# Bfloat16 transposes of modulated rows in a hybrid decoder layer

## The diff under test

For tiles 3 to 7, VectorE multiplies each block of rows by its own factor and by (1 + scale) times the gain as a row in float32, GpSimd adds the shift as a row and rounds to bfloat16 (`sb_hrow`, in the place of the rows), TensorE turns the result by bfloat16 transposes, two transpose groups to a bank, and ScalarE only copies to `sb_hT`. Tiles 0 to 2 keep the float32 way. The scale and shift columns go to DRAM by a store of ScalarE's queue and come back as rows, broadcast to 128 partitions. The building of the first convolution taps moves on GpSimd from tile 2 to tile 7. The semaphores of four constant loads become one, counted to 64, and pairs of the weight casts share one; these last edits, and the bank and SBUF bookkeeping, are left out where "..." stands.

```diff
@@ -56,10 +56,15 @@
 P1_CASTS = {1: 2, 2: 2, 3: 1, 4: 1}
 P2_CASTS = (0, 1, 3, 4, 5)
 P3_CASTS = 3
+FIRST_ROWS = 3
 
 STREAM = stream_order()
 SLOT = [(0, 2, 3, 1)[n % 4] for n in range(len(STREAM))]
 STREAM_AT = {p: n for n, p in enumerate(STREAM)}
+
+
+def cast_of(k):
+    return k // 2 if k < 4 else k - 2
 
...
@@ -109,8 +114,10 @@
         o += [("gate", i, j) for j in range(4)] + [("val", i, j) for j in range(4)]
         o += [("gate", i, j) for j in range(4, 8)]
         for j in range(4, 8):
-            if i < NT - 1:
+            if i + 1 < FIRST_ROWS:
                 o += [("tr", i + 1, 2 * j - 8), ("tr", i + 1, 2 * j - 7)]
+            elif i + 1 < NT:
+                o += [("tr", i + 1, j - 4)]
             o += [("val", i, j)]
     for g in range(8):
         for t in range(8):
@@ -157,7 +164,7 @@
     if kind == "row":
         return ("act_row", n + 1)
     if kind == "tr":
-        return h_ready(i, n)
+        return h_ready(i, n if i < FIRST_ROWS else 2 * n + 1)
     if kind == "conv":
         return ("act_conv", 16 * i + 2 * n + 2)
...
@@ -206,6 +214,7 @@
         ada_st = [at("ada%d" % k, 8 * KB * k, [128, 2048], F32) for k in range(8)]
         s_all = at("s", 64 * KB, [128, 8, 32, 128], BF16)
         xn = [at("xn%d" % k, (96 + 4 * k) * KB, [128, 1024], F32) for k in range(8)]
+        hrow = [at("hrow%d" % k, (96 + 4 * k) * KB, [128, 1024], BF16) for k in range(8)]
         glu_all = at("glu_all", 64 * KB, [128, 4, 8, T], BF16)
         gluw = [glu_all[:, k, :, :] for k in range(4)]
...
@@ -326,6 +338,18 @@
                     last = pe.transpose(out=b[:, u * 128:(u + 1) * 128],
                                         in_=xn[4 * (i % 2) + u][:, kc * 128:(kc + 1) * 128], identity=ident32)
                 last.then_inc(sem["pe_tr"], 1)
+
+            def row_transposes(i, pair):
+                b = take("tr", i, pair).ap().bitcast(BF16)
+                on.wait_ge("dve_init", 4)
+                on.wait_ge("pool_hrow", 4 * (i - FIRST_ROWS + 1))
+                for half in range(2):
+                    kc = 2 * pair + half
+                    for u in range(4):
+                        last = pe.transpose(out=b[:, half * 512 + u * 128:half * 512 + (u + 1) * 128],
+                                            in_=hrow[4 * (i % 2) + u][:, kc * 128:(kc + 1) * 128],
+                                            identity=identb[:, :])
+                    last.then_inc(sem["pe_tr"], 1)
 
             def in_proj(kind, i, n, w):
                 b = take(kind, i, n)
@@ -449,9 +473,11 @@
                 for j in range(4, 8):
                     in_proj("gate", i, j, gluw[2])
                 for j in range(4, 8):
-                    if i < NT - 1:
+                    if i + 1 < FIRST_ROWS:
                         transposes(i + 1, 2 * j - 8)
                         transposes(i + 1, 2 * j - 7)
+                    elif i + 1 < NT:
+                        row_transposes(i + 1, j - 4)
                     in_proj("val", i, j, gluw[3])
 
             for g in range(8):
@@ -527,6 +553,14 @@
                                bias=shift_col[:, kc:kc + 1],
                                scale=a_col[:, kc:kc + 1]).then_inc(sem["act_hT"], 1)
 
+            def h_pair(i, pair):
+                on.wait_ge("pe_tr", 8 * i + 2 * pair + 2)
+                both = bank("tr", i, pair).ap().bitcast(BF16)
+                for half in range(2):
+                    act.activation(out=h_strip_by_phase(i, 2 * pair + half),
+                                   in_=phases(both[:, half * 512:half * 512 + 512]),
+                                   func=AF.Copy).then_inc(sem["act_hT"], 1)
+
             def x_scale(i, u):
                 b = 4 * (i % 2) + u
                 on.wait_ge("pool_rstd", 4 * i + u + 1)
@@ -555,6 +589,9 @@
                                func=AF.Copy).then_inc(sem["act_row"], 1)
             for kc in (0, 2, 4, 6):
                 h_out(0, kc)
+            act.dma_start(out=scr_mod.rearrange("k (c q) -> q k c", q=128),
+                          in_=small[:, 8:24].rearrange("q (k c) -> q k c", k=2),
+                          allow_slow_non_contiguous=True).then_inc(sem["st_mod"], 16)
             for i in range(NT):
                 for j in range(4):
                     glu_gate(i, j)
@@ -563,16 +600,19 @@
                 if i == 0:
                     for j in range(4, 8):
                         glu_gate(i, j)
-                if i + 1 < NT:
+                if i + 1 < FIRST_ROWS:
                     for u in range(4):
                         x_scale(i + 1, u)
                 if i > 0:
                     for j in range(4, 8):
                         glu_gate(i, j)
                 store_a(i, 0)
-                if i + 1 < NT:
+                if i + 1 < FIRST_ROWS:
                     for kc in range(8):
                         h_out(i + 1, kc)
+                elif i + 1 < NT:
+                    for pair in range(4):
+                        h_pair(i + 1, pair)
             store_a(NT - 1, 1)
 
             def v_norm(c):
@@ -779,6 +819,13 @@
                 dve.tensor_scalar(out=xn[b][:, :], in0=xn[b][:, :], scalar1=rstd1[u][:, 0:1],
                                   scalar2=None, op0=ALU.mult).then_inc(sem["dve_xn"], 1)
 
+            def h_scaled(i, u):
+                b = 4 * (i % 2) + u
+                on.wait_ge("ld_mod", 32)
+                on.wait_ge("pool_rstd", xrank[u])
+                dve.scalar_tensor_tensor(out=xn[b][:, :], in0=xn[b][:, :], scalar=rstd1[u][:, 0:1], in1=a_bc[:, :],
+                                         op0=ALU.mult, op1=ALU.mult).then_inc(sem["dve_xs"], 1)
+
             def ada(kc):
                 on.wait_ge("ld_ada%d" % kc, 16)
                 for blk in range(2):
@@ -836,6 +883,7 @@
             dve.memset(ones_bf.ap(), 1.0).then_inc(sem["dve_init"], 1)
             dve.memset(eps_col, EPS).then_inc(sem["dve_init"], 1)
             on.wait_ge("ld_const", 32)
+            dve.tensor_copy(out=identb[:, :], in_=ident32).then_inc(sem["dve_init"], 1)
             for u in range(4):
                 xprep_a(0, u)
                 ada(u)
@@ -861,12 +909,12 @@
                                   op1=ALU.add).then_inc(sem["dve_hT"], 1)
             for i in range(NT):
                 if i == 1:
-                    on.wait_ge("ld_wst", 32)
+                    on.wait_ge("ld_wst", 64)
                     dve.tensor_tensor(out=wsTm[:, :, :], in0=wst_f.ap().rearrange("p (h t) -> p h t", h=8),
                                       in1=maskT[:, :].unsqueeze(1).to_broadcast([128, 8, 128]),
                                       op=ALU.mult).then_inc(sem["dve_wsm"], 1)
                 if i == 2:
-                    on.wait_ge("ld_bs", 16)
+                    on.wait_ge("ld_wst", 64)
                     for h in range(8):
                         on.wait_ge("pe_mod", 2 + h // 4)
                         b3 = bank("mod", 0, 1 + h // 4)[:, (h % 4) * 128:(h % 4) * 128 + 128]
@@ -876,13 +924,18 @@
                 if i == 4:
                     gate_rows()
                 nxt = i + 1 < NT
+                rows = FIRST_ROWS <= i + 1 < NT
                 if nxt:
                     for u in range(2 if i > 0 else 4):
                         xprep_a(i + 1, u)
+                    if rows:
+                        h_scaled(i + 1, 0)
                 for j in range(4):
                     glu_val(i, j)
                     if nxt and i > 0 and j < 2:
                         xprep_a(i + 1, j + 2)
+                    if rows and j < 3:
+                        h_scaled(i + 1, j + 1)
                 for kc in range(2 * (i % 4), 2 * (i % 4) + 2):
                     if 0 < i < 4:
                         gate_acc(kc)
...
@@ -1154,17 +1207,41 @@
                 src = gate_f[kc] if n < 8 else val_f[kc]
                 pool.tensor_copy(out=glu_all[:, n // 8:4:2, kc, :], in_=src[:, :, :]).then_inc(sem["pool_cast"], 1)
 
+            def add_shift(i, u):
+                b = 4 * (i % 2) + u
+                on.wait_ge("dve_xs", 4 * (i - FIRST_ROWS) + u + 1)
+                pool.tensor_tensor(out=hrow[b][:, :], in0=xn[b][:, :], in1=shift_bc[:, :],
+                                   op=ALU.add).then_inc(sem["pool_hrow"], 1)
+
+            def rstd_of(i, u):
+                if i > 1:
+                    if i - 1 < FIRST_ROWS:
+                        on.wait_ge("act_xn", 4 * (i - 2) + u + 1)
+                    else:
+                        on.wait_ge("dve_xs", 4 * (i - 1 - FIRST_ROWS) + u + 1)
+                rstd(u, 5)
+
+            def prepare(i):
+                if i < FIRST_ROWS:
+                    for u in range(4):
+                        rstd_of(i, u)
+                else:
+                    rstd_of(i, 0)
+                    for u in range(1, 4):
+                        rstd_of(i, u)
+                        add_shift(i, u - 1)
+                    add_shift(i, 3)
+
             for n in range(16):
                 cast_rows(n)
```

(38 more changed lines are left out.)

## The program it belongs to

```python
def rmsnorm(x, g):
    x32 = x.astype(jnp.float32)
    y = x32 * lax.rsqrt(jnp.mean(x32 * x32, axis=-1, keepdims=True) + EPS)
    return y.astype(x.dtype) * g

mod = c @ w_ada[l] + b_ada[l]
shift, scale, gate = jnp.split(mod, 3, axis=-1)
h = rmsnorm(x, g_pre[l]) * (1.0 + scale[:, None, :]) + shift[:, None, :]
p = h @ w_in[l]                     # 1024 x 8192, eight column groups
y_a = conformer_conv_branch(...)    # val * sigmoid(glu), convolution of width 31, LayerNorm, silu, product
y_b = sgu_branch(...)               # gelu(u) * (128x128 causal mixing of LayerNorm(gelu(v))) * silu(z), product
merged = sigmoid(gA) * y_a + sigmoid(gB) * y_b
x = x + gate[:, None, :] * (merged @ w_o[l])
return rmsnorm(x, g_final)
```

## Baseline

| | |
|---|---|
| time, median of 3 runs | 1385.42 us (1385.38 to 1387.69) |
| the profiled execution | 1392.22 us, span of its slowest core 1390.7 us |
| spans of the eight cores | 1383.2 to 1390.7 us |
| granted TensorE clock, mean | 0.989 to 0.992 |
| busy, of the span | PE 97%, DVE 55%, ACT 43%, POOL 26% |
| chain that ended last | PE 86%, DMA 6% |
| DMA queue 10 (stores of the GLU output) | 25,344 packets, 16.78 MB, 3.9% of 16 engines' span |
| DMA busy share, first 5 of 40 slices (35 us each) | 0.9, 0.9, 0.8, 0.9, 0.9 |

### Profiler output for the unedited kernel

The page is one execution under the profiler, slowest core; times in us unless marked ns, Lnnn a source line. Parts: engine busy times, 40 slices in busy tenths (PEclk is TensorE's granted clock), DMA queues, the critical chain, the costliest instruction groups (busy, mean ns, idle before and its releaser), DMA issues.

```text
span 1390.7 us, 21307 instructions; the slowest of 8 cores (1383.2 to 1390.7 us)
## 1 busy us (share of the span) xinstructions
PE 1347.4 (97%) x6630; PEld 645.1 (46%) x6630; DVE 759.3 (55%) x1284; ACT 594.8 (43%) x926; POOL 355.0 (26%) x320
## 2 busy tenths in 40 slices
PE   4999999999999989999999999999999999999997
PEld 0445555545565534444444444444444444444443
DVE  5166744424555565377268357537638627736734
ACT  0244444427677744336135225324423513613533
POOL 0412300007676233033033013104203303303301
PEclk9899999999999999999999999999999999999999
DMA  9989999636879779466468367457457637645733
GB/s 277 319 263 191 202 169 203 160 102 130 166 137 150 187 199 195 155 234 215 174 191 263 127 221 258 152 186 234 160 178 238 217 125 239 214 179 200 255 124 150
DMA packets 109950, 269.01 MB, mean 193 GB/s; under 512 B 6288, under 2 KB 74256, under 8 KB 92432
## 3 DMA queue, kind: packets, MB, share of 16 engines
q1 hardware_dynamic: 67856, 234.09, 51.6%
q0 software_dynamic: 16640, 16.78, 12.0%
q10 hardware_dynamic: 25344, 16.78, 3.9%
HBM read 248.75 MB, written 50.33 MB: 215 GB/s over the span
## 4 chain that ended last, share of the span: by engine, by line
PE 86%; DMA 6%; SPq 3%; DVE 3%; issue 2%; ACT 0%; POOL 0%; DVEq 0%; ACTq 0%; POOLq 0%
PE ps L334 51%; PE ps L342 8%; PE ps L505 7%; PE ps L367 7%; PE ps L463 6%; DMA sb_R<-scr_a 3%; PE ps L473 2%; DMA sb_xn<-x 2%; PE ps L326 2%; SPq L1338 2%; DMA sb_wb<-scr_w 1%; SPq L1340 1%; PE ps L356 1%; DVE sb_S L931 1%; DVE sb_small L750 0%
## 5 line engine op out<-in xcount | busy, mean ns | idle before, releaser
L334 PE MATMUL ps<-sb_hT,sb_wb 128*128 128x512 bf16 x2560 | 579.4, 380 | 2.7 <-DMA sb_wb<-scr_w 2.4
L334 PEld LDWEIGHTS ps<-sb_hT,sb_wb 128*128 128x128 bf16 x2560 | 250.8, 98 | 307.1 <-issue 9.4
L334 PE MATMUL ps<-sb_hT,sb_glu_all 128*128 128x512 bf16 x896 | 198.4, 379 | 0.9 <-ACT sb_hT L526 0.9
L1201 POOL TENSOR_TENSOR sb_S<-sb_S,sb_sq 128x512 f32<-128x512 f32 x56 | 81.5, 1455 | 461.5 <-ACT sb_sq L632 458.4
L334 PEld LDWEIGHTS ps<-sb_hT,sb_glu_all 128*128 128x128 bf16 x896 | 87.6, 98 | 102.1 <-issue 2.8
L1213 POOL TENSOR_TENSOR sb_t32a<-sb_ys,sb_meanB 128x512 f32<-128x512 bf16 x64 | 83.6, 1315 | 187.5 <-DVE sb_meanB L970 99.2
L505 PE MATMUL ps<-sb_s,sb_wb 128*128 128x512 bf16 x512 | 121.5, 379 | 5.0 <-DVE sb_s L921 5.0
L1112 POOL TENSOR_TENSOR sb_small<-sb_small 128x1 f32<-128x1 f32 x92 | 56.9, 618 | 268.9 <-DVE sb_small L759 183.6
L463 PE MATMUL ps<-sb_wb,sb_hT 128*128 128x512 bf16 x512 | 122.0, 382 | 0.0
L1061 DVE TENSOR_TENSOR sb_mbt<-ps,sb_sg 128x512 bf16<-128x512 f32 x64 | 44.3, 692 | 142.3 <-PE ps L342 139.6
L342 PE MATMUL ps<-sb_ys,sb_wb 128*128 128x512 bf16 x512 | 120.9, 379 | 0.0
(11 more groups left out here) (112 smaller groups left out, 1452.8 us busy)
## 6 DMA issues: line engine op xcount, KB each, us to landing
sb_wb<-scr_w SPq DMA_DIRECT2D x128, 1024.0 KB, 7.3
sb_xn<-x SPq DMA_DIRECT2D x32, 512.0 KB, 21.4
sb_xf<-x SPq DMA_DIRECT2D x32, 512.0 KB, 11.2
out<-sb_xf SPq DMA_DIRECT2D x30, 512.0 KB, 3.9
scr_w<-w_in POOLq DMA_DIRECT2D x10, 1024.0 KB, 33.8
sb_ada<-w_ada SPq DMA_DIRECT2D x8, 1024.0 KB, 21.2
scr_a<-sb_aTs ACTq DMA_DIRECT2D x16, 512.0 KB, 15.5
sb_R<-scr_a SPq DMA_DIRECT2D x32, 256.0 KB, 7.4
```

Source lines behind the costliest of these rows:

```text
L334: last = pe.matmul(b[:, :], w[:, kc, (n % 4) * 128:(n % 4) * 128 + 128], h_strip(i, kc), start=(kc == 0), stop=(kc == 7))
L1201: pool.tensor_tensor(out=S2[:, :], in0=S2[:, :], in1=sq[j % 2][:, :], op=ALU.add).then_inc(sem["pool_s2"], 1)
```

## On the chip

Change in run time: +2.1%.

The changed kernel takes 1416.24 us (median of 4 runs, 1413.29 to 1621.86) against 1386.56 us before on the same chip: ratio 1.0206, 95% interval 1.0184 to 1.0229. It is 29.7 us slower. Some executions of any kernel here, such as the one at 1621.86 us, are slowed by a lower granted clock on the cores of one or both dies; ratios, intervals and traces are taken from the others. The profiled executions took 1416.67 and 1392.22 us, so 24.5 us of it can be followed in the two traces. What is left is that the profiled execution of the kernel before was itself 5.7 us above its median.

A forecast was written before the change was run, and what follows sets the result against it. Where the change acts, TensorE was taken to bound the time. Transposes -8.7, waits for rows +10, store +2 and mask product +1 summed to +4 us: 1389 us, between 1379 and 1398, slower at 0.50.

The forecast's parts named there:

- The transposes' saving: On TensorE's path, 160 transposes changed from float32 to bfloat16 would each save 0.055 us, removing 8.7 us.
- The wait for finished rows: TensorE's first transpose waits for four finished blocks: 8.4 us of VectorE and GpSimd work against 6.4 margin, 2 us per tile.
- The store: At the start, 2,048 four-byte packets of scale and shift columns go ahead of tile 1's rows: up to 4.4 us, taken as 2.
- The mask product behind the broadcasts: In tile 1, VectorE's mask product also waits for the final gain behind two broadcasts: taken as 1 us.

## Review

### Why the prediction was wrong

The forecast was slower by 4 us (1389 us, range 1379 to 1398); it came out slower by 29.7 us, at 1416.24. The direction was right, the size was not: two costs were sized too small and one was missing. Point by point:

- **The transposes' saving (8.7 us).** Right, though the working of 160 x 0.055 us gives 8.8. Eight bfloat16 transposes take 0.45 us where eight float32 ones took 0.87; 20 such pairs of groups give 8.5 us (0.425 each by the rounded marks).
- **The wait for finished rows (2 us in each of five tiles, 10 in all).** Right in kind, 2.71 us in size, 13.6 in all (five such waits on each of the eight cores). The estimate had foreseen the alternation of VectorE and GpSimd on the large operations, and a product did take 3.28 us in place of 1.28 behind an addition. It missed that GpSimd's small power pays as well (1.50 us in place of 0.56), and the addition took 2.34 us, at the upper end of the 1.9 to 2.4 given. With the addition left out, and the store written as rows of 64 bytes, the waits went on most cores (three kept one of 6 to 11 us) and the kernel took 0.9973 of the time of the kernel before (interval 0.9940 to 1.0005).
- **The clock (not in the sum).** This step was missing. Behind four of the five waits on core 2 the granted clock averages 0.61 to 0.67 over some 4 us, a mean over both levels of 1.2 and 2.4 GHz, after TensorE had stood still for 2.71 us; before, products ran without a gap and it stayed at 1.00. With twelve useless matmuls put into each wait, in the changed kernel with that other store, the clock stayed at 1.00 and the first stage was 5.6 us shorter.
- **The store (2 us, at most 4.4).** This is the step that failed most. It priced each four-byte packet at the 34 ns of engine time that a packet of the GLU stores took. Put alone into the kernel before, the store cost 13.7 us (1.0098, interval 1.0070 to 1.0127). A store of 2,048 packets of 64 bytes, put there in its stead, delayed nothing. So the price of a packet could not be carried over from larger packets, and not even the busy share of the queue shows it: the store's queue has 2.5% of the engines' time there, while on the same core all queues together fell from 311 to 236 GB/s, a load of the rows of tile 1 took 37.7 us in place of 23.9, and the GLU weights came later too.
- **The mask product behind the broadcasts (1 us).** About right by the median core, and larger on some. VectorE stood idle for 1.8 to 2.6 us ahead of it, and in tile 1 TensorE then waited for scaled rows on six of eight cores, 0.7 to 3.6 us, 1.2 by the median; on the slowest core it did not wait. The late loads have a part in it: with the store written as rows of 64 bytes VectorE stood idle as long (2.1 to 2.7 us), and TensorE waited there on no core.

The outcome has two main causes of about equal size. One is the store of the scale and shift columns in four-byte elements while the DMA engines are needed for the first rows and weights: 13.7 us alone. With it written as 64-byte rows instead, the changed kernel was at 1.0096 of the kernel before (interval 1.0058 to 1.0133, 13.4 us over) in place of 1.0206, so in the changed kernel, too, the four-byte store was worth about 1.1%, some 15 us. The other is the chain of product and addition that VectorE and GpSimd cannot overlap: 13.6 us of waits and 5.6 us of slow matmuls behind them, less the 8.5 us saved. With GpSimd's addition left out as well, the ratio went from 1.0096 to 0.9973.

The terms add up to 13.7 + 13.6 + 5.6 - 8.5 = 24.4 us, against 24.5 us between the two profiled executions and 29.7 us between the medians. That the first two agree is in part chance, as 13.7 us is the difference of whole times on another chip. Inside the changed kernel the store's delay was 8.6 us by the median core (12.7 on the slowest core, against the same core before), and the tiles cost 14.1 us where 13.6 + 5.6 - 8.5 gives 10.7; the wait in tile 1 is 1.2 us of the rest, and some 2 us of it were not traced.

The Trainium skill, SBUF — State Buffer, section "Who interferes with whom", states that a VectorE instruction with two SBUF inputs contends with a GpSimd instruction that reads SBUF, and that the port pair that they share is an exclusive lock. The trace agrees: a product of two SBUF tiles that starts 0.14 us into a GpSimd addition takes 3.28 us in place of 1.28, while VectorE's products with one input in PSUM keep their 0.68 us beside GpSimd's work.

The Trainium skill, DMA: Bandwidth & Descriptors, section "Why small descriptors are slow (HBM only)", states a fixed overhead for each packet and fixed descriptor data for each DMA operation. Such a price alone does not give what was measured: a store of 2,048 elements cost 13.7 us at four bytes, and one of 2,048 elements of 64 bytes delayed nothing.

### What to carry to other kernels

Before a small tensor is sent to DRAM to change its layout, look at the contiguous bytes of each element of the transfer: a store of 8 KB in four-byte elements cost 13.7 us here, and in 64-byte rows it delayed nothing, at the price of another order of the channels that the kernel would have to undo. The loss does not show in the busy share of the store's queue but in the time to landing, the store's own and that of the loads beside it. Moving work from ScalarE to VectorE and GpSimd at once must be priced as one serial chain where both read SBUF tiles, small operations too, and compared with the margin ahead of TensorE. A wait of TensorE costs more than its length, here 2.7 us plus about 1.1 for the slow matmuls behind it.

### What the runs showed of the hardware that was not expected

- In the kernel before, 512 four-byte elements written side by side, unread, delayed the first transposes by 19 us and the whole kernel by 1.8%, more than 2,048 did (13.4 us, 1.0%); written 64 bytes apart they cost 2 us at the first transposes. No run here tells why.
- On core 2 of the changed kernel with the store as 64-byte rows, the granted clock averaged 0.57 to 0.63 in the 4 us behind four of five idle stretches of 2.71 us each, and 1.00 in the 2.4 us behind the remaining one, which was as long.
- Without the additions ahead of its weight casts, GpSimd was held for 30.7 us at the issue of one of them on one core, and TensorE then waited 6 to 11 us in tile 3 on three of eight cores. That GpSimd was held because it came sooner was not tested.
